# A two-layer trunk on one core: weight sums of the second feed-forward in other places, small start rows on another queue

## What was changed

At the start, ten small loads (`ld_small`) are issued from ScalarE's queue after its first two activations; eight loads of the bias rows (`bsb`) get a semaphore of their own, waited for only where they are read, and go to the end of the start's loads on SyncE's queue. The first panel of the input projection is loaded right after modulation panel 6 instead of after the tables. In the second feed-forward, VectorE makes S1, S2 and S3 of the next gate panel during the up products, S4 of it ahead of `post` 0, S1 and S2 of the up panel around `post` 1, and its S3 and S4 in the down section. ScalarE copies the first gate product ahead of its last copy of `h`, and makes the high part of S4 one section later. GpSimd makes the low part of the down weights after the first of the gate weights, where it was after all seven. The waits that count the small loads change from 18 to 10 in both places, and the gate of the chunked mixer waits for `ld_bsb`.

```diff
@@ -328,28 +328,21 @@
             sp.dma_start(xin[:, 4:6, :], ctx_in[0].rearrange("(t p) d -> p t d", p=P)).then_inc(sem("ld_x"), 16)
             for q in range(5):
                 startup_panel(q)
-            rows = 0
-            for v, n in ((norm1_g.rearrange("l (k p) -> (l k) p", p=P), 16), (norm2_g.rearrange("l (k p) -> (l k) p", p=P), 16),
-                         (final_norm_g.rearrange("(k p) -> k p", p=P), 8), (ret_norm_g.rearrange("l (k p) -> (l k) p", p=P), 4),
-                         (cm_norm_g.rearrange("l (k p) -> (l k) p", p=P), 4)):
-                sp.dma_start(rows_a[rows:rows + n, :], v).then_inc(sem("ld_small"), 16)
-                rows += n
-            sp.dma_start(rows_b[:, :], b_mod.rearrange("l (k p) -> (l k) p", p=P)).then_inc(sem("ld_small"), 16)
-            sp.dma_start(dec[:, 0:8], ret_decay_f.rearrange("l h -> (l h)").partition_broadcast(P)).then_inc(sem("ld_small"), 16)
-            sp.dma_start(dec[:, 8:16], ret_decay_b.rearrange("l h -> (l h)").partition_broadcast(P)).then_inc(sem("ld_small"), 16)
-            sp.dma_start(sinkb[:, :], attn_sink.rearrange("l h -> (l h)").partition_broadcast(P)).then_inc(sem("ld_small"), 16)
-            sp.dma_start(cws[:, :, :], cm_w_s.rearrange("l g p q -> p (l g) q")).then_inc(sem("ld_small"), 16)
+            for q in range(5, 8):
+
+                sp.wait_ge(sem("use_mod"), q - 2)
+                startup_panel(q)
+                if q == 6:
+
+                    sp.dma_start(raw[0][:, :].rearrange("p (k n) -> p k n", k=KC),
+                                 win_v[0][:, :, PANEL_COL["rv"]:PANEL_COL["rv"] + 256]).then_inc(sem("ld_in0"), 16)
+
+            for to, of, n in ((S_MASK, K_MASK, 1152), (S_DIST, K_DIST + 384, P), (S_RC, K_RC, 2 * SX)):
+                sp.dma_start(K[:, to:to + n], consts[:, of:of + n]).then_inc(sem("ld_tables"), 16)
             for l in range(DEPTH):
                 for g in range(4):
                     sp.dma_start(bsb[64 * (g % 2):64 * (g % 2) + 64, l, g // 2, :],
-                                 cm_b_s[l, g].partition_broadcast(64)).then_inc(sem("ld_small"), 16)
-            for q in range(5, 8):
-
-                sp.wait_ge(sem("use_mod"), q - 2)
-                startup_panel(q)
-
-            for to, of, n in ((S_MASK, K_MASK, 1152), (S_DIST, K_DIST + 384, P), (S_RC, K_RC, 2 * SX)):
-                sp.dma_start(K[:, to:to + n], consts[:, of:of + n]).then_inc(sem("ld_tables"), 16)
+                                 cm_b_s[l, g].partition_broadcast(64)).then_inc(sem("ld_bsb"), 16)
             def a_free(a, first=False):
...
@@ -461,7 +454,6 @@
                     load_w(s, 1)
                 load_down(1, FSTEPS - 1)
-            load_in(0, 0)
             load_modb(0)
             for p in range(NP_IN):
                 load_modb(2 * p + 1)
...
@@ -546,18 +538,19 @@
             def ffn_later():
-                def lo_w(s, up):
-                    for i, (name, _, _, _) in enumerate(W_PROD):
+                def lo_w(s, up, places):
+                    for i in places:
                         pool.wait_ge(sem("hiS"), 7 * w_panel(s, up) + i + 1)
-                        lo(w_slot(wl, i), w_src(up, name), w_slot(wh, i), "loS")
-
-                lo_w(1, 0)
+                        lo(w_slot(wl, i), w_src(up, W_PROD[i][0]), w_slot(wh, i), "loS")
+
+                lo_w(1, 0, range(7))
                 lo_down(1, 0)
                 with pool.Fori(1, FSTEPS - 1) as s:
-                    lo_w(s, 1)
-                    lo_w(s + 1, 0)
+                    lo_w(s, 1, range(7))
+                    lo_w(s + 1, 0, range(1))
                     lo_down(1, s)
-                lo_w(FSTEPS - 1, 1)
+                    lo_w(s + 1, 0, range(1, 7))
+                lo_w(FSTEPS - 1, 1, range(7))
                 lo_down(1, FSTEPS - 1)
             pool.wait_ge(sem("nrms_inv"), 1)
...
@@ -744,8 +737,9 @@
                         act.wait_ge(sem("dn0_mm1"), KC * s)
                     copy(hh1[:, h, TH * t:TH * t + TH], ps[:, W_BANK[1][acc], 0:TH]).then_inc(sem("hh_rdy1"), 1)
-                def gate_panel(s):
-                    first_sum(s, 0)
+                def gate_panel(s, first=False):
+                    if not first:
+                        hi_w(s, 0, 6)
                     for i in range(3):
                         hi_w(s, 1, i)
                     gate_silu(s, 0)
...
@@ -760,14 +754,17 @@
                 def up_panel(s, last=False):
                     first_sum(s, 1)
                     if not last:
-                        for i in range(3):
-                            hi_w(s + 1, 0, i)
+                        hi_w(s + 1, 0, 0)
                     hi_down(1, s)
                     if not last:
-                        for i in range(3, 7):
+                        for i in range(1, 6):
                             hi_w(s + 1, 0, i)
-                    for n in range(4):
+                    for n in range(3):
                         h_hi(s, n)
+                    if not last:
+
+                        first_sum(s + 1, 0)
+                    h_hi(s, 3)
                 for n, t in enumerate(("T3", "T1", "T2", "T4")):
                     act.wait_ge(sem("tf_rdy"), n + 1)
...
@@ -779,6 +776,7 @@
                 act.wait_ge(sem("use_b"), 2 * FSTEPS + 2)
                 for i in range(4, 7):
                     hi_w(1, 0, i, first=True)
+                first_sum(1, 0)
                 for h in (1, 0):
                     nc.scalar.activation(gs1[:, h, :], ps[:, 3 * h, :], ACT.Silu).then_inc(sem("gs_rdy1"), 2)
                 for n, h in enumerate((1, 0)):
...
@@ -797,6 +795,17 @@
             act.wait_ge(sem("ld_c"), 32)
             ch.link(nc.scalar.activation(csil[:, :, 0], crow[:, 0, :], ACT.Silu))
             nc.scalar.activation(csil[:, :, 1], crow[:, 1, :], ACT.Silu).then_inc(sem("csil_rdy"), 1)
+            rows = 0
+            for v, n in ((norm1_g.rearrange("l (k p) -> (l k) p", p=P), 16), (norm2_g.rearrange("l (k p) -> (l k) p", p=P), 16),
+                         (final_norm_g.rearrange("(k p) -> k p", p=P), 8), (ret_norm_g.rearrange("l (k p) -> (l k) p", p=P), 4),
+                         (cm_norm_g.rearrange("l (k p) -> (l k) p", p=P), 4)):
+                act.dma_start(rows_a[rows:rows + n, :], v).then_inc(sem("ld_small"), 16)
+                rows += n
+            act.dma_start(rows_b[:, :], b_mod.rearrange("l (k p) -> (l k) p", p=P)).then_inc(sem("ld_small"), 16)
+            act.dma_start(dec[:, 0:8], ret_decay_f.rearrange("l h -> (l h)").partition_broadcast(P)).then_inc(sem("ld_small"), 16)
+            act.dma_start(dec[:, 8:16], ret_decay_b.rearrange("l h -> (l h)").partition_broadcast(P)).then_inc(sem("ld_small"), 16)
+            act.dma_start(sinkb[:, :], attn_sink.rearrange("l h -> (l h)").partition_broadcast(P)).then_inc(sem("ld_small"), 16)
+            act.dma_start(cws[:, :, :], cm_w_s.rearrange("l g p q -> p (l g) q")).then_inc(sem("ld_small"), 16)
             for k in range(KC):
                 act.wait_ge(sem("xt_mm"), k + 1)
                 copy(xT[:, k, 0:SX], ps[:, k % 2, :])
...
@@ -1352,30 +1361,34 @@
                         if last_step and n:
                             add_square(4, n - 1, SX)
-                def gate_panel(s):
+                def gate_panel(s, first=False):
+                    if not first:
+                        weight_sum(s, 0, "S4")
                     post(s, 0, 0)
+                    weight_sum(s, 1, "S1")
                     post(s, 0, 1)
-                    weight_sum(s, 1, "S1")
                     weight_sum(s, 1, "S2")
-                    post(s, 0, 2)
+                    for n in range(2, 5):
+                        post(s, 0, n)
+
+                def down_panel(s):
                     weight_sum(s, 1, "S3")
-                    post(s, 0, 3)
+                    down(s - 1, range(0, 2))
                     weight_sum(s, 1, "S4")
-                    post(s, 0, 4)
-
-                def down_panel(s, last=False):
-                    for i, name in enumerate(("S1", "S2", "S3", "S4")):
-                        down(s - 1, range(2 * i, 2 * i + 1))
-                        if not last:
-                            weight_sum(s + 1, 0, name)
-                        down(s - 1, range(2 * i + 1, 2 * i + 2))
-
-                def up_panel(s):
+                    down(s - 1, range(2, KC))
+
+                def up_panel(s, last=False):
+                    if not last:
+                        weight_sum(s + 1, 0, "S1")
                     post(s, 1, 0)
+                    if not last:
+                        weight_sum(s + 1, 0, "S2")
                     post(s, 1, 1)
                     gated(s, 0)
                     post(s, 1, 2)
                     gated(s, 1)
+                    if not last:
+                        weight_sum(s + 1, 0, "S3")
                     h_lo(s, 0)
                     post(s, 1, 3)
                     gated(s, 2)
```

(11 more changed lines are left out.)

## What the kernel has to compute

```python
def swiglu(z, wg, wu, wd):                 # 1024 -> 2816 -> 1024
    return (jax.nn.silu(z @ wg) * (z @ wu)) @ wd

for l in range(2):
    mx = jnp.split(silu_c @ w_mod[l] + b_mod[l], 6, axis=-1)
    zx = modulate(rms_norm(x, norm1_g[l]), mx[0], mx[1])
    ...                                    # mixers of three head groups on zx @ w_in[l]
    x = x + mx[2] * (jnp.concatenate([ret_x, att_x, cm_x], axis=-1) @ w_out[l])
    x = x + mx[5] * swiglu(modulate(rms_norm(x, norm2_g[l]), mx[3], mx[4]), w_gate[l], w_up[l], w_down[l])
return rms_norm(x, final_norm_g)
```

## Where the time went without the edit

| what | value |
|---|---|
| median of the timed runs | 1860.38 us |
| profiled execution, its own time | 1862.09 us |
| its span | 1860.3 us |
| TensorE busy | 1645.2 us (88%) |
| VectorE / ScalarE / GpSimd busy | 821.7 / 593.3 / 614.6 us |
| share of the chain that ended last: TensorE, VectorE, ScalarE, issue, SyncE's queue | 74%, 12%, 5%, 5%, 2% |
| second feed-forward, one step (from one S1 of the up panel to the next) | 33.15 us |
| TensorE busy in 1636 to 1669 us, about one step | 31.93 of 33.00 us |
| granted clock in 1533 to 1801 us | 1.00 |
| TensorE busy in 0 to 50 us | 22.42 us |

### One profiled run, no edit

One profiled execution on the slowest core, in us unless ns is written; L12 is line 12 of the kernel. 1 busy time (PEld: TensorE's weight loads), 2 busy tenths in 40 slices (PEclk: granted clock), 3 DMA queues, 4 the chain that ended last, 5 costly groups with the idle time before them and its releaser, 6 DMA issues.

```text
span 1860.3 us, 25723 instructions
## 1 busy us (share of the span) xinstructions
PE 1645.2 (88%) x10030; PEld 1363.4 (73%) x10030; DVE 821.7 (44%) x1335; ACT 593.3 (32%) x1013; POOL 614.6 (33%) x331
## 2 busy tenths in 40 slices
PE   4789994688979999999999998996679799999997
PEld 2567773446867888888888887775456688888986
DVE  3442134662442322322232245516463667667575
ACT  4212222653152111111111116322552543333433
POOL 0711232001214323223232221333103377677771
PEclk9889997889989999999999998988699899999999
DMA  6534640000234222233323210131000323233221
GB/s 249 188 110 135 179 113 4 1 1 1 68 113 159 91 91 74 85 113 113 113 91 105 74 46 23 55 82 46 1 1 23 113 71 111 90 103 100 74 84 46
DMA packets 122195, 155.24 MB, mean 83 GB/s; under 512 B 20352, under 2 KB 89872, under 8 KB 122128
## 3 DMA queue, kind: packets, MB, share of 16 engines
q1 hardware_dynamic: 122128, 154.32, 25.7%
HBM read 152.21 MB, written 2.10 MB: 83 GB/s over the span
## 4 chain that ended last, share of the span: by engine, by line
PE 74%; DVE 12%; ACT 5%; issue 5%; SPq 2%; POOL 1%; DMA 1%; DVEq 0%; ACTq 0%; POOLq 0%
PE ps L1832 12%; PE ps L1833 12%; PE ps L1834 11%; PE ps L2144 3%; PE ps L2145 3%; PE ps L2146 3%; PE ps L2241 2%; PE ps L2243 2%; PE ps L2242 2%; PE ps L1757 2%; PE ps L2030 2%; PE ps L2256 2%; PE ps L2052 2%; PE ps L2258 2%; PE ps L2257 2%
## 5 line engine op out<-in xcount | busy, mean ns | idle before, releaser
L516 POOL TENSOR_TENSOR wl<-raw,wh 128x1024 fp32r<-128x1024 f32 (+1 forms) x182 | 364.1, 2010 | 773.4 <-ACT wh L638 773.3
L1832 PE MATMUL ps<-zh,wh 128*128 128x512 f32 x1248 | 439.0, 352 | 10.5 <-POOL zl L516 5.7
L1833 PE MATMUL ps<-zl,wh 128*128 128x512 f32 x1248 | 436.0, 349 | 0.0
L1834 PE MATMUL ps<-zh,wl 128*128 128x512 f32 x1248 | 431.7, 346 | 0.0
L1832 PEld LDWEIGHTS ps<-zh,wh 128*128 128x128 f32 x1248 | 238.9, 191 | 74.6 <-issue 33.1
L638 ACT ACTIVATE wh<-raw 128x1024 fp32r<-128x1024 f32 (+1 forms) x182 | 155.3, 869 | 355.1 <-PE ps L1834 254.6
L1834 PEld LDWEIGHTS ps<-zh,wl 128*128 128x128 f32 x1248 | 238.0, 191 | 31.7
L1833 PEld LDWEIGHTS ps<-zl,wh 128*128 128x128 f32 x1248 | 238.6, 191 | 28.6
L1690 DVE TENSOR_TENSOR hf<-gs,ps 128x512 f32<-128x512 f32 (+1 forms) x44 | 22.4, 551 | 269.9 <-ACT gs L1051 269.9
L516 POOL TENSOR_TENSOR wl_d<-raw_d,wh_d 128x1024 fp32r<-128x1024 f32 x42 | 100.2, 2407 | 117.7 <-ACT wh_d L638 117.7
L1709 DVE SCALAR_TENSOR_TENSOR xT<-ps,modcol,xT 128x512 f32<-128x512 f32 (+1 forms) x176 | 104.1, 616 | 63.2 <-PE ps L2146 61.8
(11 more groups left out here) (286 smaller groups left out, 2952.4 us busy)
## 6 DMA issues: line engine op xcount, KB each, us to landing
raw<-in_w_gate_dram SPq DMA_DIRECT2D x22, 1024.0 KB, 5.5
raw<-in_w_up_dram SPq DMA_DIRECT2D x22, 1024.0 KB, 6.7
raw_m<-in_w_mod_dram SPq DMA_DIRECT2D x22, 1024.0 KB, 5.1
raw_d<-in_w_down_dram SPq DMA_DIRECT2D x21, 1024.0 KB, 4.9
raw<-in_w_in_dram SPq DMA_DIRECT2D x14, 1024.0 KB, 5.4
raw<-in_w_mod_dram SPq DMA_DIRECT2D x11, 1024.0 KB, 5.3
raw_n<-in_w_mod_dram SPq DMA_DIRECT2D x9, 1024.0 KB, 5.2
raw<-in_w_out_dram SPq DMA_DIRECT2D x32, 256.0 KB, 4.3
```

Of the source, the lines that this page charges most:

```text
L516: nc.gpsimd.tensor_tensor(dst, src, hi.bitcast(F32), ALU.subtract).then_inc(sem(done), 1)
L1832: MM(dst, wt_h[:, h, w], zh[:, k, c0:c1], start=(k == 0), stop=False)
L1833: MM(dst, wt_h[:, h, w], zl[:, k, c0:c1], start=False, stop=False)
L1834: last = MM(dst, wt_l[:, h, w], zh[:, k, c0:c1], start=False, stop=(k == KC - 1))
```

## A guess before measuring

TensorE was taken to bound both places, nearly always busy in the second feed-forward and waiting for a load at the start. Sum: 1860.4 - 8.5 (start) - 3 (first panel) - 9 (later steps) = 1840 us, range 1830 to 1852.

## Measured

Run time stayed within half a per cent, down by 0.37%.

| | before | after |
|---|---|---|
| median of nine timed runs | 1861.91 us (1857.86 to 1866.1) | 1853.77 us (1848.84 to 1858.65) |
| ratio, 95% interval | | 0.9963 (0.9946 to 0.998) |
| profiled execution, its span | 1860.3 us | 1849.8 us |
| first matmul of the input projection | 65.84 us | 58.59 us |
| one step of the second feed-forward | 33.15 us | 32.69 us |

The kernel is faster by about 7 us by the ratio (0.0037 of 1861.9); the forecast was 1840 us, a gain of 20.

A forecast was written before the change was run, and what follows sets the result against it.

The forecast's parts named there:

- The start: Start: small rows early on another queue and the panel ahead of the tables gain 8.5 us, all kept; 9.6 at best.
- The term for the earlier load of the first projection panel: Start: GpSimd's 2.55 us wait for the weight panel goes, as the panel now loads ahead of the tables.
- The first seven-product step: First seven-product panel: the 3.8 us wait for the first product's copy goes, the remaining chain starts later; gain 3 us.
- counter-case: Later steps: three slow sums ahead of `post` cost 17 us, start gives only 5; 1872 us; slower by over 0.2%: chance 0.05.
- Each later step: Second feed-forward, later steps: shorter waits at the gate products and down weights gain 1.0 us a step, 9 us in all.
- The first of these terms: Down section of each later step: keeping two sums saves about 0.6 us.
- The second: Each later step: the earlier copy of the first gate product gives 0.3 us.
- The third: Seventh gate product: its 0.87 us wait for `post` shrinks little, as earlier copies of `h` pay for S4 ahead of it.

## Review

### Why the prediction was wrong

The change makes the kernel about 7 us faster, a ratio of 0.9963 (0.9946 to 0.998), against a forecast of 20 us in a range of 8 to 30. **The whole gain comes from the start: with only the start's part the kernel took a ratio of 0.9949, 9.5 us faster. The feed-forward's part alone made it 2.0 us slower (1.0011), because each wait that it removed at the gate products was replaced by one as long.** In the profiled execution of the changed kernel the feed-forward's gain adds up to 0.2 us, where 12 were forecast: the first seven-product step lost 1.3 us, the eight steps behind it gained 3.5, the last step lost 0.5, and a stretch at half clock near the end cost 1.6.

**The start, forecast 8.5 us: held.** The forecast said that TensorE's 8.14 us of idle time for the last small row would go and the lead would be kept. TensorE went on at 24.45 us instead of 31.38, the first projection matmul came at 58.59 instead of 65.84 us, and 9.5 us were measured. The term for the earlier load of the first projection panel was about right at its place (1.7 us at the first matmul, measured by putting that load back alone) but did not show in the time (a ratio of 0.9951 against 0.9949 with it). Loading it ahead of modulation panel 7 also has a price: TensorE waits 2.42 us for that panel, and 1.37 us with the load put back. The eight bias rows, which nothing at the start reads, had kept the old queue issuing from 21.09 us for 8.34 us, behind the ten other small loads; so a good part of the wait was for them alone, but the two moves were not run apart.

**The first seven-product step, forecast a gain of 3 us: it lost about 1.** This step failed. The forecast took away the 3.8 us wait for the copy of the first product and allowed 0.8 us for what comes next, without naming or timing it. Once the copy came early, VectorE went through `post` 0, S1, `post` 1, S2 and `post` 2 in that order just while GpSimd made the low part of the down weights. S1 took 2.93 us and S2 2.49 us, against 0.68 and 0.69 us alone, so that TensorE's seventh product started 3.77 us late. After this stall the clock stayed at 1.2 GHz for 6.8 us, before the change for 3.4 us, which made it worse; but with the feed-forward untouched and only the small loads moved, the old stall was followed by 6.8 us as well, and 0.8 us of the lead was lost there. So the longer stretch can be chance. With `post` 1 and `post` 2 put ahead of the two sums in this step alone, the stall shrank to one of 1.4 us for the low down weights, the low clock went, and the ratio was 0.9909.

The Trainium skill, SBUF — State Buffer, section "SBUF: two separate sides", says that VectorE's operations with two SBUF inputs and GpSimd's use one shared port pair that whoever starts first holds for its whole instruction. The rows agree with it: S1 (1491.64 us) starts just behind a GpSimd subtraction (1491.62 us) and takes 2.93 us, where an estimate by that rule is one subtraction (half of 5.15) and its own 0.68, 3.3 us; the `post`s, which read PSUM and one SBUF operand, keep their 0.41 us beside the same GpSimd work. The forecast had the slow sums in its counter-case, but counted them for the later steps only.

**Each later step, forecast a gain of 1.0 us: 0.44 us measured** (33.17 to 32.73 us, on average over eight steps). The forecast gave 0.6 us to the down section, because it keeps two weight sums of four, 0.3 us to the earlier copy of the first product, and next to nothing to the wait for `post` 2. The first of these terms failed: the down section went from 11.60 to 11.47 us, 0.13 us, as TensorE still waited there for VectorE's evacuations. The second held: the weight loads of the gate products had waited 2.6 us in eight steps for that copy and no longer do, and the gate products went from 11.55 to 11.24 us.

The third came out as small as forecast, but in a way that the forecast had wrong. It followed VectorE's `post` and took the copies of `h` to come earlier. The wait for `post` 2 went altogether, and the copies of `h` came too late, because ScalarE works through its queue in order. The change put S3 of the next panel behind `gated` 1 (`gated` is VectorE's product of the two panels), ScalarE waited 4.53 us for it with the high copies, and the copies of `h` stood behind those. TensorE's third gate product therefore waited 0.92 us for the low part of `h` in each of nine steps, 8.3 us in all, where it had waited 7.8 us for `post` 2. With S3 moved ahead of `gated` 0 and nothing else changed, a step took 32.00 us. That is 1.17 us less than before the change, a little more than was forecast, but from the gate products (10.51 us) and not from the down section (still 11.47 us). The Trainium skill, TensorE: Matmul & The Clock Gate, section "Architectural detail: the array is 16× 32×32, not 1× 128×128", has ScalarE's and VectorE's queues as strictly first in, first out. The rows of this step agree: the first quarter of `h` was ready at 1650.27 us and ScalarE idle, but its copy came at 1655.72 us, behind the high copies that waited.

**The end:** in the profiled execution of the changed kernel, and in three others, the clock fell to 1.2 GHz for 3.4 us at the last down section and cost 1.6 us; in the kernel before and in three others it did not. With the feed-forward's part alone the last stretch lost 4.4 us: the clock was low for 3.4 us at the last down section and then for 13.7 us, where the kernel before had one stretch of 6.8 us. Its 2.0 us over the kernel before are less than that, and ten of its eleven timed runs show a lower granted clock (0.932 to 0.935) than all 17 of the kernel before (0.936 to 0.939). The forecast had nothing on this. Whether the order of the instructions brings the low clock is open: at the last down section it was seen with and without the feed-forward's part.

With both corrections the kernel took 1838.97 us, a ratio of 0.9872 or 23.8 us less than the kernel before, which took 1863.08 us beside it; 20 us were forecast. That the time is 1 us from the forecast 1840 is luck in part. So the gain was to be had; it was not in this order of the instructions.

### What to carry to other kernels

When a wait goes, name the next thing that the same instruction waits for, and give it a time, before booking the old wait as gain. Spreading work over the gaps of an in-order engine moves every consumer of that work too: check for each moved operation what stands behind its consumer in the consumer's queue, here the copies of `h` behind a weight copy. And small loads that only a late stage reads should not be counted in the semaphore of an early wait: taking eight bias rows out of one wait, and ten others to another queue, gave the whole gain of this change.

### What the runs showed of the hardware that was not expected

- A VectorE addition of two SBUF operands (128x512) took 0.68 us alone and 2.93 us beside a GpSimd subtraction of 128x1024; one with a PSUM operand (128x256) took 0.41 to 0.43 us in either case.
- In the first seven-product step TensorE stood still for the same 3.8 us in six executions. The clock was then at 1.2 GHz for 3.4 us in two of them and for 6.8 us in four, one of which had the feed-forward untouched. A stall of 1.9 us before the last down section was followed by 3.4 us at 1.2 GHz in four of eight executions and by none in the other four; what decides it was not tried.
- Among the nine timed runs of the changed kernel time and mean granted clock go together, from 1848.84 us at 0.939 to 1858.65 us at 0.934; the instructions are the same in all.
- Ten loads issued from ScalarE's queue did not hold up its own work: its first evacuation starts 1.57 us after TensorE's first matmul (15.47 after 13.90 us), before the change 1.58 us (14.19 after 12.61). That first matmul itself waits for the tokens and comes 1.3 us later, and about as much later in the five other executions with the new start; why they land later was not tried.
